# Retention samples: two sequences per state update, and PSUM emptied ahead of the reciprocal

**Trace summary.** How to read it: one execution, slowest core, us unless ns; L and a number is a source line. 1 busy time by engine, 2 the same in 40 slices (tenths; PEclk the granted TensorE clock), 3 DMA queues, 4 the chain that set the end, 5 groups by cost and what they waited for, 6 DMA issues and landing times.

```text
span 2935.8 us, 42461 instructions
## 1 busy us (share of the span) xinstructions
PE 2878.7 (98%) x17576; PEld 2717.4 (93%) x17576; DVE 1195.6 (41%) x1468; ACT 696.2 (24%) x1206; POOL 145.9 (5%) x114
## 2 busy tenths in 40 slices
PE   8999999999999999999999999998999999999999
PEld 8789969969987999999999999975899999999999
DVE  6343443444344633233332345456543333333333
ACT  3231131123123322111221132135322221122111
POOL 0000000000000200000000012134220000000000
PEclk9999999999999999999999999999999999999999
DMA  3221132122113111111111112220011111111112
GB/s 131 94 87 60 39 135 67 44 100 76 60 58 115 41 51 41 46 47 45 46 43 46 43 43 82 68 84 15 22 44 47 47 43 43 49 43 46 44 46 77
DMA packets 91092, 173.21 MB, mean 59 GB/s; under 512 B 9792, under 2 KB 15168, under 8 KB 90304
## 3 DMA queue, kind: packets, MB, share of 16 engines
q1 hardware_dynamic: 89056, 166.10, 17.9%
q10 hardware_dynamic: 1920, 5.41, 0.8%
HBM read 142.54 MB, written 25.56 MB: 57 GB/s over the span
## 4 chain that ended last, share of the span: by engine, by line
PE 92%; DVE 4%; ACT 2%; issue 1%; DMA 0%; POOL 0%; SPq 0%; ACTq 0%; DVEq 0%
PE ps L1274 81%; PE ps L1415 2%; PE ps L1421 1%; DVE wlo L835 1%; PE ps L1672 1%; PE ps L1314 1%; PE ps L1410 1%; PE ps L1645 1%; DVE s L945 1%; PE ps L1656 1%; PE ps L1398 1%; PE ps L1383 1%; ACT e_a L753 1%; ACT o_tok L623 1%; PE ps L1442 0%
## 5 line engine op out<-in xcount | busy, mean ns | idle before, releaser
L1274 PE MATMUL ps<-hhi,whi 128*128 128x352 f32 x3168 | 689.4, 326 | 11.7 <-DVE hlo L843 8.5
L1274 PE MATMUL ps<-hlo,whi 128*128 128x352 f32 x3168 | 686.7, 325 | 0.0
L1274 PE MATMUL ps<-hhi,wlo 128*128 128x352 f32 x3168 | 681.7, 323 | 0.0
L1274 PEld LDWEIGHTS ps<-hhi,whi 128*128 128x128 f32 x3168 | 537.6, 189 | 13.9 <-DVE hlo L843 8.5
L1274 PEld LDWEIGHTS ps<-hhi,wlo 128*128 128x128 f32 x3168 | 542.7, 189 | 0.0
L1274 PEld LDWEIGHTS ps<-hlo,whi 128*128 128x128 f32 x3168 | 540.6, 188 | 0.0
L835 DVE TENSOR_TENSOR wlo<-wraw,whi 128x512 fp32r<-128x512 f32 x424 | 333.2, 793 | 471.2 <-ACT whi L569 471.1
L569 ACT CAST whi<-wraw 128x512 fp32r<-128x512 f32 x424 | 261.0, 619 | 1105.6 <-PE ps L1274 1099.7
L873 DVE TENSOR_TENSOR x<-ps,x 128x1056 f32<-128x1056 f32 x168 | 211.0, 1256 | 541.4 <-PE ps L1274 541.3
L1274 PE MATMUL ps<-ahi,whi 128*128 128x352 f32 x1920 | 416.2, 325 | 2.1 <-DVE x L873 2.1
L1274 PE MATMUL ps<-alo,whi 128*128 128x352 f32 x1920 | 414.6, 324 | 0.0
(11 more groups left out here) (163 smaller groups left out, 1658.2 us busy)
## 6 DMA issues: line engine op xcount, KB each, us to landing
wraw<-in_weights SPq DMA_DIRECT2D x424, 256.0 KB, 2.6
s<-in_state_in SPq DMA_DIRECT2D x32, 512.0 KB, 3.7
out_state_s<-s SPq DMA_DIRECT2D x32, 512.0 KB, 2.8
zr<-z_a ACTq DMA_DIRECT2D x40, 132.0 KB, 2.4
x<-in_xT SPq DMA_DIRECT2D x8, 528.0 KB, 8.5
rope_tab<-in_tables SPq DMA_DIRECT2D x4, 1056.0 KB, 4.9
out_yT<-x SPq DMA_DIRECT2D x8, 528.0 KB, 2.7
out_state_p<-s_ret SPq DMA_DIRECT2D x4, 512.0 KB, 2.8
```

Source lines behind the costliest of these rows:

```text
L1274: mm = pe.matmul(ps[:, 3 * (m % 2) + t, 0:TB], a[:, slot, w], b[:, s * KG + k, t * TB:(t + 1) * TB], start=(first and j == 0), stop=(last ...
```

**Starting point.**

| what | before |
|---|---|
| median of 3 runs | 2937.08 us (2935.84 to 2937.14) |
| profiled execution, its own time | 2937.58 us |
| span of the profile | 2935.8 us |
| TensorE busy | 2878.7 us (98%) |
| VectorE busy | 1195.6 us (41%) |
| ScalarE busy | 696.2 us (24%) |
| TensorE in the chain that ended last | 92% |
| VectorE in that chain | 4% |
| line 1274, large products, in that chain | 81% |
| granted TensorE clock | 0.996 |

**Reference program.**

```python
def retention(h, s0, pos, w_in, w_out):
    ...
    def step(S, xs):
        qi, ki, vi = xs
        cross = jnp.einsum('bihd,bhde->bihe', qi * q_dec[None, :, :, None], S)
        S = S * c_dec[None, :, None, None] + jnp.einsum('bjhd,bjhe->bhde', ki * k_dec[None, :, :, None], vi)
        return S, cross
    ...
    o = o * lax.rsqrt(jnp.mean(o * o, axis=-1, keepdims=True) + EPS)
```

**Change tried.** The eight sequences are taken in the order 0, 2, 1, 3, 4, 6, 5, 7. The 128 rows are ordered by group: each 32 rows hold the four terms of two sequences. In step c two products run, each on 32 rows, for two sequences and one half of the key features; the update then covers that half of both states, so a state is complete after two steps, and its store waits for the second. Two key selections per head replace eight. The subtractions that form the low terms become one operation over all rows with a column of 0 and -1. In the chunk loop of VectorE the sample update stands ahead of the reciprocal.

```diff
@@ -77,6 +77,7 @@
 C_EPS = C_GAIN + 4 * DT
 C_EPS_Q = C_EPS + 1
 C_BM = C_EPS_Q + 1
+C_NK, C_NV = C_BM + 2, C_BM + 3
 C_QN, C_KN, C_QX, C_KX = (C_BM + NB + i for i in range(4))
 C_SINK = C_KX + 1
 C_SINKS = C_SINK + NPAIR * PH
...
@@ -93,6 +94,9 @@
 HU = 2 * CH
 UNITS = NPAIR * HU
 SMP_SLOT = (4, 17)
+
+
+ORDER = (0, 2, 1, 3, 4, 6, 5, 7)
 
 
 def trunk(nc, xT, weights, tables, attn_tables, consts, ret_masks, ret_decays, attn_consts,
...
@@ -151,8 +155,8 @@
         hc = at("hc", o_r + 9888, [P, 6], F32)
         k_smp = at("k_smp", o_r + 9920, [P, DK], F32R)
         sc_smp = at("sc_smp", o_r + 10944, [P, NS], F32R)
-        k4 = at("k4", o_r + 11072, [P, 2, 4, NS], F32)
-        v4 = at("v4", o_ahi, [P, 4, 4, NS], F32)
+        k4 = at("k4", o_r + 11072, [P, 2, 4, 4, NS // 4], F32)
+        v4 = at("v4", o_ahi, [P, 4, 4, 4, NS // 4], F32)
         o_t = at("o_t", o_ahi, [P, 4, TOK], F32)
         tmp = at("tmp", o_alo, [P, 4, TOK], F32)
         s0 = at("s0", o_alo, [P, S0_RING, 2, DV], F32)
...
@@ -345,6 +349,10 @@
         def f32(ap):
             return ap.bitcast(F32)
 
+        def by_term(tokens):
+
+            return tokens.rearrange("p (g n) -> p g n", g=4).unsqueeze(2).to_broadcast([P, 4, 4, NS // 4])
+
         def s0_count(h, b):
 
             return h * (16 * S0_USES[b % S0_RING]) + 16 * (b // S0_RING)
...
@@ -391,14 +399,14 @@
                 sp.dma_start(x[:, k, :], xT[:, k, :]).then_inc(x_in[k], 16)
 
             def store_state(h, b):
-                sp.wait_ge(s0_upd, h * NB + (b + 1))
-                sp.dma_start(state_s[b, h].rearrange("(j p) e -> p j e", j=2), s0[:, b % S0_RING, :, :]
+                sp.wait_ge(s0_upd, h * NB + (b // 2 * 2 + 2))
+                sp.dma_start(state_s[ORDER[b], h].rearrange("(j p) e -> p j e", j=2), s0[:, b % S0_RING, :, :]
                              ).then_inc(s0_out[b % S0_RING], 16)
 
             def load_state(h, b):
                 if b >= S0_RING:
                     sp.wait_ge(s0_out[b % S0_RING], s0_count(h, b))
-                sp.dma_start(s0[:, b % S0_RING, :, :], state_in[b, h].rearrange("(j p) e -> p j e", j=2)
+                sp.dma_start(s0[:, b % S0_RING, :, :], state_in[ORDER[b], h].rearrange("(j p) e -> p j e", j=2)
                              ).then_inc(s0_in[b % S0_RING], 16)
 
             def ret_head(h, first):
...
@@ -885,7 +893,7 @@
                 dve.tensor_tensor(ssum[:, :], ssum[:, :], sq[:, k % 2, :], ALU.add).then_inc(sum_done, 1)
 
 
-            N_SEQ = 12 + (CH + 1) + 3 + 2
+            N_SEQ = 12 + (CH + 1) + 3
             seq = [0]
 
             def link(h, ins):
...
@@ -928,10 +936,11 @@
                 dve.tensor_scalar(k_tok[:, c % 2, :], ps[:, score_bank(c), 0:DK], kdec, None, ALU.mult
                                   ).then_inc(kt_kept, 1)
 
-            def select(h, b):
-
-                dve.tensor_scalar(k_sel[:, b % 2, :], f32(k_smp[:, :]), cst[:, C_BM + b:C_BM + b + 1], None, ALU.mult
-                                  ).then_inc(sel_ready, 1)
+            def select(h):
+
+                for half in range(2):
+                    dve.tensor_scalar(k_sel[:, half, :], f32(k_smp[:, :]), cst[:, C_BM + half:C_BM + half + 1], None,
+                                      ALU.mult).then_inc(sel_ready, 1)
 
             def spread_queries(h):
...
@@ -940,21 +949,20 @@
                 dve.tensor_copy(rows.rearrange("p b (j n) -> p b j n", j=2)[:, :, :, 0:NT],
                                 qk[:, 0:2, SEQ:TOK].rearrange("p j (b t) -> p b j t", b=NB)).then_inc(qsel_ready, 1)
 
-            def update_sample(h, b):
-                dve.wait_ge(sts_done, h * NB + (b + 1))
-                dve.scalar_tensor_tensor(out=s0[:, b % S0_RING, :, :], in0=s0[:, b % S0_RING, :, :],
+            def update_samples(h, c):
+
+                slot = c // 2 * 2 % S0_RING
+                part = s0[:, slot:slot + 2, c % 2, :]
+                dve.wait_ge(sts_done, h * NB + (c + 1))
+                dve.scalar_tensor_tensor(out=part, in0=part,
                                          scalar=hc[:, H_CDS:H_CDS + 1], in1=ps[:, 0:2, :],
                                          op0=ALU.mult, op1=ALU.add).then_inc(s0_upd, 1)
 
-            def stack(h, whole, parts, low):
+            def stack(h, whole, parts):
 
                 link(h, dve.tensor_copy(parts, whole))
-                for k, rows in enumerate(low):
-                    ins = dve.tensor_tensor(parts[rows, :], whole[rows, :], f32(parts[rows, :]), ALU.subtract)
-                    if k + 1 < len(low):
-                        ins.then_inc(dve_seq, 1)
-                        seq[0] += 1
-                return ins
+                return dve.scalar_tensor_tensor(out=parts, in0=f32(parts), scalar=cst[:, C_NK:C_NK + 1], in1=whole,
+                                                op0=ALU.mult, op1=ALU.add)
 
             def update_state(h, c):
                 dve.wait_ge(st_done, h * CH + (c + 1))
...
@@ -998,39 +1006,36 @@
                         rope(h, m // 2, mt)
 
 
-                odd = (slice(32, 64), slice(96, 128))
                 for m in range(4, 8):
                     split(quad, 2 * m, 2 * m + 2)
                     if m == 4:
                         dve.wait_ge(dve_seq, h * N_SEQ + seq[0])
-                        dve.tensor_copy(k4[:, :, :, :], qk[:, 2:4, SEQ:TOK].unsqueeze(2).to_broadcast([P, 2, 4, NS])
-                                        ).then_inc(four_ready, 1)
+                        for j in range(2):
+                            dve.tensor_copy(k4[:, j, :, :, :], by_term(qk[:, 2 + j, SEQ:TOK])).then_inc(four_ready, 1)
                         spread_queries(h)
                     elif m == 5:
                         mask_scores(h, CH)
                         decay_keys(h, CH)
                         dve.wait_ge(sc_kept, h * (CH + 1) + 1)
-                        stack(h, sc_t[:, 0, 0:NS], sc_smp[:, :], odd).then_inc(sel_ready, 1)
+                        stack(h, sc_t[:, 0, 0:NS], sc_smp[:, :]).then_inc(sel_ready, 1)
                         dve.wait_ge(kt_kept, h * (CH + 1) + 1)
-                        link(h, stack(h, k_tok[:, 0, :], k_smp[:, :], odd))
+                        link(h, stack(h, k_tok[:, 0, :], k_smp[:, :]))
+                        select(h)
                     read_normed(m, n + (2 * m + 2), tmp[:, m - 4, :])
                     dve.wait_ge(mt_free, mt + (m + 1))
-                    dve.tensor_copy(v4[:, m - 4, :, :], tmp[:, m - 4, SEQ:TOK].unsqueeze(1).to_broadcast([P, 4, NS])
-                                    ).then_inc(four_ready, 1)
+                    dve.tensor_copy(v4[:, m - 4, :, :, :], by_term(tmp[:, m - 4, SEQ:TOK])).then_inc(four_ready, 1)
                 mask_scores(h, 0)
                 decay_keys(h, 0)
                 dve.wait_ge(v_kept, h * 9 + 9)
-                low = slice(64, 128)
-                dve.tensor_tensor(v_smp[low, :], ps[low, 4, :], f32(v_smp[low, :]), ALU.subtract).then_inc(vs_ready, 1)
-                select(h, 0)
+                dve.scalar_tensor_tensor(out=v_smp[:, :], in0=f32(v_smp[:, :]), scalar=cst[:, C_NV:C_NV + 1],
+                                         in1=ps[:, 4, :], op0=ALU.mult, op1=ALU.add).then_inc(vs_ready, 1)
                 for c in range(CH):
                     update_state(h, c)
                     if c + 1 < CH:
                         mask_scores(h, c + 1)
                         decay_keys(h, c + 1)
-                        select(h, c + 1)
+                    update_samples(h, c)
                     inverse_rms(h, c)
-                    update_sample(h, c)
                 inverse_rms(h, CH)
                 assert seq[0] == N_SEQ
...
@@ -1427,7 +1432,7 @@
 
                 pe.wait_ge(v_kept, h * 9 + 8)
                 pe.wait_ge(vs_ready, h + 1)
-                pe.wait_ge(sel_ready, h * (1 + NB) + 1)
+                pe.wait_ge(sel_ready, h * 3 + 1)
                 pe.matmul(ps[0:NS, 7, :], sc_smp[:, :], v_smp[:, :], start=True, stop=False)
 
             def sample_queries(h, b0):
...
@@ -1438,19 +1443,21 @@
                 for b in (b0, b0 + 1):
                     for j in range(2):
                         g = 2 * (b - b0) + j
-                        col = (2 * b + j) * NS
+                        col = (2 * ORDER[b] + j) * NS
                         mm = pe.matmul(ps[g * NS:(g + 1) * NS, 7, :], q_sel[:, col:col + NS], s0[:, b % S0_RING, j, :],
                                        start=(b0 == 0 and g > 0), stop=(b0 == NB - 2))
                 if b0 == NB - 2:
                     mm.then_inc(oq_done, 1)
 
-            def sample_state(h, b):
-
-                pe.wait_ge(sel_ready, h * (1 + NB) + (1 + (b + 1)))
-                pe.wait_ge(s_upd, h * CH + (b + 1))
-                for j in range(2):
-                    mm = pe.matmul(ps[:, j, :], k_sel[:, b % 2, j * P:(j + 1) * P], v_smp[:, :],
-                                   start=True, stop=True)
+            def sample_states(h, c):
+
```

(25 more changed lines are left out.)

**Forecast.** The prediction took TensorE as the engine that ends last in the retention chunks, its one regular wait there being for VectorE. Its terms, -10.1 - 1 - 4 + 3, summed to -12 us, giving 2925 us, range 2920 to 2931.

**Effect.** New time over old: 0.996, so close to no change.

| what | before | after |
|---|---|---|
| median, same chip | 2936.46 us, 6 runs (2933.74 to 2938.95) | 2923.91 us, 6 runs (2922.2 to 2927.68) |
| ratio after to before | | 0.996, 95% interval 0.9947 to 0.9973 |
| profiled execution, its own time | 2937.58 us | 2926.69 us |
| its span | 2935.8 us | 2924.9 us |
| VectorE busy | 1195.6 us | 1186.1 us |

The kernel became 12.55 us faster by the medians, 10.9 us by the two spans.

What follows compares the result with a forecast made beforehand.

Steps and rivals of the forecast that it cites:

- The stalls on the sample update: Retention chunks: TensorE's 15 waits for VectorE to empty PSUM banks 0 and 1 would go, minus 10.1 us.
- The restart of the pipeline behind a stall: TensorE in the retention chunks: fifteen restarts of the pipeline would be saved, about 1 us in all.
- The overlap of the two products on 32 rows each: Sample products, disjoint rows and different banks: would overlap, saving 0.1 to 0.2 us in each of 32 chunks, minus 4 us.
- The end of each head: Last output turn: reciprocal and scaling come later with nothing to cover them, plus 0.8 us, four times, 3 us.
- The later reciprocal is absorbed in the middle chunks: Middle chunks: the output's turn comes over 3 us later and absorbs the delay of the reciprocal, 1.3 us behind.
- Stacking and masks do not matter in the projections: Projections: stacking and the masks act where VectorE has time; no size was given.

**Why the prediction was right, and where two of its terms missed.**

The main cause of the measured outcome is the order on VectorE. Before the change the sample update stood behind a reciprocal that waited for ScalarE, and TensorE waited for the update before it could overwrite PSUM banks 0 and 1: 10.1 us in 15 stalls. With nothing but the update put ahead of the reciprocal, the kernel took 2926.61 us against 2935.51, ratio 0.9965 (0.9954 to 0.9975). The full change had 0.996 (0.9947 to 0.9973). With everything but the order the kernel took 2936.97 us, ratio 1.0007 (0.9998 to 1.0017), and the 15 stalls were back with 8.4 us.

The profiled executions show where the time went. The table sums, over the four retention heads, the time from the first product of keys and values to the turn of the sample output behind the first slab of the gate product, in us, from the starts in the timelines of one execution each. The column "128 rows" is the full change with its sample products put back on all 128 rows, which leaves out the restriction of the sums to one group.

| part of the stretch | before | order alone | 128 rows | full change |
|---|---|---|---|---|
| first chunks | 43.10 | 41.14 | 41.20 | 40.79 |
| 12 steps without sample queries | 82.14 | 70.35 | 70.32 | 72.24 |
| 8 steps with them | 56.39 | 56.35 | 56.37 | 56.13 |
| ends of the heads, with the first gate slab | 63.27 | 65.77 | 65.80 | 64.78 |
| all | 244.90 | 233.61 | 233.69 | 233.94 |

The order alone takes 11.29 us out of these stretches and the full change 10.96, the same as the difference of its spans (10.9 us). All that the full change adds to the order is worth nothing there, and by their intervals the runs cannot tell the two apart.

The prediction said 2925 us by the sum -10.1 - 1 - 4 + 3 = -12; measured were 2923.91 us, 12.55 less than before by the medians. Point by point:

- The stalls on the sample update, -10.1 us. Right: none is left.
- The restart of the pipeline behind a stall, -1 us for 15 stalls. Right in kind, too small. With the order alone a step without queries fell from 6.85 to 5.86 us, 0.99 us, though the idle time listed before its state product was only 0.74. The rest, 0.25 us, was put at 0.07. A state read that runs into the next product is recorded at 1.88 us and takes 1.72 from start to start, so 0.16 us of it overlap its successor; a stalled start loses this and runs slower by 0.07 to 0.08 (1.95 against 1.88 us). The table's first two lines fall by 1.96 and 11.79 us with the order alone; less the 10.13 us of idle time listed at the 15 stalls, the term is 3.6 us.
- The overlap of the two products on 32 rows each, 0.1 to 0.2 us in each of 32 chunks, -4 us. This is the term that failed: 233.94 us against 233.69 with all 128 rows is a loss of 0.25 us in these stretches, and that kernel took 2924.86 us, the same within its interval. The overlap itself is there, since each of the two is recorded at 0.50 us and so are both together. What failed is that it saves TensorE time. From its start to the start of the read of the prompt state, the pair takes 0.43 us instead of 0.54. But it starts later behind the turn before it (0.53 against 0.36 us), and the read takes longer behind it (1.82 against 1.72 us, start to start). Together that is 2.78 against 2.62 us in a step without sample queries; in a step with them the 32 rows gain 0.03 us. The prediction also read 0.70 us, the length of the records, as the price of a pair, where the chain of waits with the order alone shows 0.47 us behind full-array work. And it took the overlap from eight attention passes that finish in 1.13 us though recorded at about 0.37 each. That alone does not show it: four full-array products, recorded at 0.59 us each, also finish in 1.88, since records of neighbours overlap. The Trainium skill, TensorEngine Tiling (Array Packing), Key Properties, says that changing the tiling mode, not just the tile, drains TensorE. The traces agree: in the chain of waits the first full-array work behind products of another tiling takes 0.18 to 0.20 us longer, both behind the 32-row pair (1.91 to 1.92 against 1.72) and behind the sample queries, which write 32 columns each (0.65 against 0.47).
- The end of each head, +3 us. Right in kind, near in size for the order: 10.65 us against 9.85, 0.80 us in the last head. The gate product behind it then started 0.41 us after the start of the turn instead of 0.66, which fits that the sample update, for which this product also waits, was now done in time. With that the term is +2.5 us over the four heads for the order alone (65.77 against 63.27) and +1.5 in the full change (64.78), whose pair is shorter there.
- The later reciprocal is absorbed in the middle chunks. Right: in one of them the scaling starts at 155.30 and ends at 155.99, the turn of the output comes at 158.66, and no turn in a middle chunk is listed as waiting for it.
- Stacking and masks do not matter in the projections. Nothing contradicts it: outside the retention stretches the executions before and after differ by under 0.1 us. They were not run one by one.

So the sum came near partly by luck. The term for the restarts was too small by 2.6 us and the one for the overlap too large by about 4, and these offset each other in part. Measured in the stretches, the same sum is -10.1 - 3.6 + 0.3 + 2.5 = -10.9 us: stalls, restarts, the loss by the 32 rows over all parts of a head, and the ends as the order alone makes them. The other 1.6 us of the medians' difference lie within the spread of the runs (2922.2 to 2927.68 us after), and no cause is claimed for them.

**What to carry to other kernels.**

Where one engine frees a buffer that the bottleneck wants, look at what stands ahead of that instruction in the same engine's stream: a tiny operation that waits for a third engine can cost more than all the arithmetic around it, and exchanging two lines removes it if the delayed one has cover. Then look at the last iteration, where the cover is missing. Products on parts of the array between full-array products should be priced from the start of the work before them to the end of the first product behind them, and not by the length of their records: here that stretch took 2.78 us with 32 rows and 2.62 with 128.

**What was not expected of the hardware.**

- Two products on 32 rows each ran side by side (each recorded at 0.50 us, and both together at 0.50), yet saved nothing where full-array work stood on both sides. By starts, the pair came 0.17 us later behind the work before it and the read behind it took 0.10 us longer, against 0.11 us saved in between. In the chain of waits the read took 1.92 us instead of 1.72.
- A stall of TensorE listed as 0.74 us cost 0.99 us of the step: the overlap of neighbouring products, 0.16 us, went too, and the restart took 0.07 to 0.08 us more.
- A table load of 1.28 us on ScalarE, once in each of three heads, reached TensorE through three instructions of VectorE (the reciprocal, a product and the sample update) as stalls of 0.32 to 0.54 us.
